# First layer: the last four output channels by token half, the second norm by token half, and the first feed-forward products in another order

### What does this kernel compute?

```python
def rms_norm(x, gain):
    xf = x.astype(jnp.float32)
    y = xf * lax.rsqrt(jnp.mean(xf * xf, axis=-1, keepdims=True) + EPS)
    return (y * gain.astype(jnp.float32)).astype(x.dtype)

def modulate(h, shift, scale):
    return h * (1 + scale) + shift

def swiglu(h, w1, w3, w2):
    return (jax.nn.silu(h @ w1) * (h @ w3)) @ w2
...
    for layer in range(DEPTH):
        ...
        x = x + mx[2] * (ox @ w_out[layer])
        tokens = modulate(rms_norm(x, norm2_g[layer]), mx[3], mx[4]).reshape(-1, d)
        if not last:
            ctx = ctx + mc[2] * (oc @ w_out[layer])
            hc2 = modulate(rms_norm(ctx, norm2_g[layer]), mc[3], mc[4])
            tokens = jnp.concatenate([hc2.reshape(-1, d), tokens], axis=0)
        i = layer // 2
        if layer % 2 == 0:
            y = swiglu(tokens, ffn_w1[i], ffn_w3[i], ffn_w2[i])
        else:
            y = moe_swiglu(tokens, router_w[i], moe_w1[i], moe_w3[i], moe_w2[i])
        x = x + mx[5] * y[tokens.shape[0] - b * n_lat:].reshape(b, n_lat, d)
        if not last:
            ctx = ctx + mc[5] * y[:b * n_ctx].reshape(b, n_ctx, d)
```

### What does the change do?

In the first layer the output channels 4 to 7 are multiplied for the context columns first (four products "woc"), and then for the latent columns. The second norm is taken for the context columns, with its own sum of squares and inverse root, between the latent products, and for the latent columns behind them. The first feed-forward step runs its products in the order h1, h2, h1 and h2 of the second column, h5, h3, h6, h7, h4; the latent sum of squares and its spread stand between these products. ScalarE modulates four of the latent tiles and VectorE the other four, and ScalarE copies the first products h1 out earlier.

```diff
--- before.py
+++ after.py
@@ -1332,7 +1332,43 @@
                         by_channel(("wo", l, 4 * n + c), kslot(where["wo", l, n]), c, oT, lo,
                                    ks=(2, 3) if l else range(DT))
                     fill_frees(("wo", l, n), ("wo", l, 4 * n + 3))
+                    if l == 0:
+                        out_project_by_half()
+                        return
                 norm(2 * l + 1, lo)
+
+            def squares_sum(key, ready, ts):
+
+                pe.wait_ge(*ready)
+                o = product(key)
+                for t in ts:
+                    ins = mm(o[:, t:t + 1], squares(1)[:, 0, t * P:(t + 1) * P], const("ones")[:, 0:1])
+                ins.then_inc(*filled(key))
+
+            def spread_root(key, ready, ts):
+
+                pe.wait_ge(*ready)
+                o = product(key)
+                for t in ts:
+                    ins = mm(o[:, t * P:(t + 1) * P], rstd[:, t:t + 1].to_broadcast([P, P]), ident)
+                ins.then_inc(*filled(key))
+
+            def out_project_by_half():
+
+                pe.wait_ge(*weights(("wo", 0, 1)))
+                w = kslot(where["wo", 0, 1])
+                for name, cols in (("woc", slice(0, CTX)), ("wo", slice(CTX, TOK))):
+                    for c in range(4):
+                        key = (name, 0, 4 + c)
+                        o = product(key)
+                        for k in range(DT):
+                            ins = mm(o[:, cols], w[:, k, c * P:(c + 1) * P], oT[:, k, cols], k == 0, k == DT - 1)
+                        ins.then_inc(*filled(key))
+                        if key == ("wo", 0, 4):
+                            squares_sum("ss_ctx", when("added_ctx", DT - 1), (0, 1))
+                        if key == ("wo", 0, 5):
+                            spread_root("rstd_ctx", when("root_ctx", 0), (0, 1))
+                fill_frees(("wo", 0, 1), ("wo", 0, 7))
 
             def ffn():
                 for half, (f0, f1) in enumerate(FF_PARTS):
@@ -1348,22 +1384,36 @@
                                     ins = mm(o[:, 0:CTX], a[:, k, w, :], x[:, k, :], k == 0, k == 3)
                                 ins.then_inc(*filled(key))
 
-                            for w1 in ((0, 1) if u == (0, 0) else () if u == (0, 1) else (w,)):
-                                for h, a in enumerate((a11, a12)):
-                                    if f == 0:
-                                        pe.wait_ge(*when("mod", (1, 4 * h + 3)))
-                                    quarter((f"h{h + 1}", (f, w1)), a, xblock(h, 0), w1)
+                            if u == (0, 0):
+                                pe.wait_ge(*when("mod", (1, 3)))
+                                quarter(("h1", (0, 0)), a11, xblock(0, 0), 0)
+                                squares_sum(("ss", 1), when("added_lat", DT - 1), (2, 3))
+                                pe.wait_ge(*when("mod", (1, DT - 1)))
+                                quarter(("h2", (0, 0)), a12, xblock(1, 0), 0)
+                                spread_root(("rstd", 1), when("inverse_root", 1), (2, 3))
+                                quarter(("h1", (0, 1)), a11, xblock(0, 0), 1)
+                                quarter(("h2", (0, 1)), a12, xblock(1, 0), 1)
+                                pe.wait_ge(*when("xcomb", 1))
+                                pe.wait_ge(*when("wcomb", (0, 1)))
+                                quarter(("h5", u), wcomb(0, 1), xcomb(1), 0)
+                                pe.wait_ge(*when("mod_act", 5))
+                                pe.wait_ge(*when("mod_late", 7))
+                                pe.wait_ge(*when("wcomb", (0, 4)))
+                                quarter(("h3", u), wcomb(0, 4), xblock(1, 1), 0)
+                                for name, i in (("h6", 2), ("h7", 3)):
+                                    pe.wait_ge(*when("xcomb", i))
+                                    pe.wait_ge(*when("wcomb", (0, i)))
+                                    quarter((name, u), wcomb(0, i), xcomb(i), 0)
+                                pe.wait_ge(*when("xcomb", 4))
+                                quarter(("h4", u), a22, xcomb(4), 0)
+                                continue
+                            for h, a in enumerate(() if u == (0, 1) else (a11, a12)):
+                                quarter((f"h{h + 1}", u), a, xblock(h, 0))
                             for name, i in (("h6", 2), ("h7", 3), ("h5", 1)):
-                                if u == (0, 0):
-                                    pe.wait_ge(*when("xcomb", i))
                                 pe.wait_ge(*when("wcomb", (f, i)))
                                 quarter((name, u), wcomb(f, i), xcomb(i))
-                            if u == (0, 0):
-                                pe.wait_ge(*when("xcomb", 4))
                             quarter(("h4", u), a22, xcomb(4))
                             pe.wait_ge(*when("wcomb", (f, 4)))
-                            if f == 0:
-                                pe.wait_ge(*when("mod_late", (1, DT - 1)))
                             quarter(("h3", u), wcomb(f, 4), xblock(1, 1))
                         fill_frees(("up", f), ("h3", (f, 1)))
                     if half:
@@ -1765,14 +1815,56 @@
                 for k in range(DT):
                     act.wait_ge(*when("normed", (n, k)))
                     if lo == 0:
-                        ins = fn(hT[:, k, 0:CTX], hT[:, k, 0:CTX], ACT.Identity,
-                                 bias=mod[:, k, 1:2], scale=mod[:, DT + k, 1:2])
-                        if n == 1:
-                            ins.then_inc(*mark("mod", (n, k)))
-                            continue
-                        step(ins)
+                        step(fn(hT[:, k, 0:CTX], hT[:, k, 0:CTX], ACT.Identity,
+                                bias=mod[:, k, 1:2], scale=mod[:, DT + k, 1:2]))
                     fn(hT[:, k, CTX:TOK], hT[:, k, CTX:TOK], ACT.Identity, bias=mod[:, k, 0:1],
                        scale=mod[:, DT + k, 0:1]).then_inc(*mark("mod", (n, k)))
+
+            def norm_by_half():
+
+                ctx_cols, lat_cols = slice(0, CTX), slice(CTX, TOK)
+                preload_sqrt()
+
+                def square(k, cols, ready, name, at):
+                    act.wait_ge(*ready)
+                    fn(squares(1)[:, k, cols], xT[:, k, cols], ACT.Square).then_inc(*mark(name, at))
+
+                def square_latents(k):
+                    square(k, lat_cols, drained(("wo", 0, k)), "square_lat", k)
+
+                mod = modv[0][:, 24:40, :]
+
+                def modulate(k, cols, s, name, at):
+                    fn(hT[:, k, cols], hT[:, k, cols], ACT.Identity, bias=mod[:, k, s:s + 1],
+                       scale=mod[:, DT + k, s:s + 1]).then_inc(*mark(name, at))
+
+                for k in range(4):
+                    square(k, slice(0, TOK), drained(("wo", 0, k)), "square", (1, k))
+                for k in range(4, DT):
+                    square(k, ctx_cols, drained(("woc", 0, k)), "square_ctx", k)
+                square_latents(4)
+                act.wait_ge(*full("ss_ctx"))
+                fn(root[:, 0:2], bank("ss_ctx")[:, 0:2], ACT.Sqrt, bias=eps, scale=1.0 / D).then_inc(*read("ss_ctx"))
+                square_latents(5)
+                act.wait_ge(*when("scales", (0, 1)))
+                for k in range(DT):
+                    if k == 4:
+                        square_latents(6)
+                    act.wait_ge(*when("normed_ctx", k))
+                    modulate(k, ctx_cols, 1, "mod", (1, k))
+                square_latents(7)
+                key = ("h1", (0, 0))
+                act.wait_ge(*full(key))
+                fn(first[0], bank(key)[:, 0:CTX], ACT.Copy).then_inc(*read(key))
+                key = ("ss", 1)
+                act.wait_ge(*full(key))
+                fn(root[:, 2:4], bank(key)[:, 2:4], ACT.Sqrt, bias=eps, scale=1.0 / D).then_inc(*read(key))
+                for k in (0, 1, 4, 5):
+                    act.wait_ge(*when("normed", (1, k)))
+                    modulate(k, lat_cols, 0, "mod_act", k)
+                key = ("h1", (0, 1))
+                act.wait_ge(*full(key))
+                fn(first[1], bank(key)[:, 0:CTX], ACT.Copy).then_inc(*read(key))
 
             def project(l):
                 lo = needed(l)
@@ -1971,10 +2063,10 @@
                     for f in range(f0, f1, 2):
                         for w in range(2):
                             u = (f, w)
-                            act.wait_ge(*full(("h1", u)))
                             if f:
+                                act.wait_ge(*full(("h1", u)))
                                 act.wait_ge(*drained(("h2", (f - 2, w)) if f > f0 else ("y6", (0, 2 + w))))
-                            fn(first[w], bank(("h1", u))[:, 0:CTX], ACT.Copy).then_inc(*read(("h1", u)))
+                                fn(first[w], bank(("h1", u))[:, 0:CTX], ACT.Copy).then_inc(*read(("h1", u)))
```

(119 more changed lines are left out.)

### What does the profiler show before the change?

One profiled execution on the slowest core, in us unless ns is written; L12 is line 12 of the kernel. 1 busy time (PEld: TensorE's weight loads), 2 busy tenths in 40 slices (PEclk: granted clock), 3 DMA queues, 4 the chain that ended last, 5 costly groups with the idle time before them and its releaser, 6 DMA issues.

```text
span 2109.1 us, 52874 instructions
## 1 busy us (share of the span) xinstructions
PE 1978.1 (94%) x23890; PEld 1332.0 (63%) x23890; DVE 664.9 (32%) x1508; ACT 353.5 (17%) x839; POOL 305.8 (14%) x273
## 2 busy tenths in 40 slices
PE   6999987889999999899879899899999999999996
PEld 3444557548888888766667666466655666666654
DVE  2043647335553555426475500110001010010102
ACT  3103635110000000213453300000000000000001
POOL 0932624000000000096351000000000000000000
PEclk9999999999999999999989899899999999999998
DMA  9223662521323222321202799999999999999995
GB/s 344 80 80 120 240 240 83 174 67 41 106 74 100 80 80 75 126 80 41 81 2 82 292 358 392 391 408 356 313 403 402 404 400 400 401 405 396 408 394 221
DMA packets 181548, 481.94 MB, mean 229 GB/s; under 512 B 11738, under 2 KB 48458, under 8 KB 181194
## 3 DMA queue, kind: packets, MB, share of 16 engines
q1 hardware_dynamic: 177008, 473.99, 60.0%
q0 software_dynamic: 768, 2.62, 0.4%
q10 hardware_dynamic: 3546, 1.91, 0.3%
HBM read 476.39 MB, written 2.10 MB: 227 GB/s over the span
## 4 chain that ended last, share of the span: by engine, by line
PE 72%; DMA 3%; DVE 2%; SPq 1%; ACT 1%; issue 1%; POOL 0%; DVEq 0%; ACTq 0%
PE bank L747 69%; DMA ring<-in_moe_w_dram 3%; PE bank L750 3%; SPq L700 1%; SPq L710 1%; ACT hT L1689 0%; ACT ring L1689 0%; DVE ring L2464 0%; DVE ring L2587 0%; DVE work L2154 0%; DVE ring L2355 0%; DVE ring L2503 0%; ACT L1689 0%; POOL ring L3085 0%; DVE hT L2154 0%
## 5 line engine op out<-in xcount | busy, mean ns | idle before, releaser
L747 PE MATMUL bank<-ring,hT 128*32 128x256 f32 (+1 forms) x10112 | 592.0, 380 | 6.6 <-DMA ring<-in_moe_w_dram 6.0
L747 PEld LDWEIGHTS bank<-ring,hT 128*32 128x32 f32 (+1 forms) x10112 | 357.5, 112 | 228.6 <-issue 20.5
L747 PE MATMUL bank<-hT,ring 128*128 128x256 f32 (+1 forms) x1392 | 438.4, 472 | 9.7 <-ACT hT L1689 4.6
L747 PE MATMUL bank<-ring 64*64 64x64 f32 (+5 forms) x3936 | 377.2, 289 | 32.8 <-issue 9.8
L747 PEld LDWEIGHTS bank<-hT,ring 128*128 128x128 f32 x1392 | 266.9, 194 | 167.8 <-issue 135.4
L747 PEld LDWEIGHTS bank<-ring 64*64 64x64 f32 (+3 forms) x3936 | 311.7, 158 | 86.2 <-issue 43.4
L747 PE MATMUL bank<-ring,gates 128*32 128x256 f32 x4928 | 278.6, 384 | 9.2 <-DMA ring<-in_moe_w_dram 9.1
L747 PEld LDWEIGHTS bank<-ring,gates 128*32 128x32 f32 x4928 | 159.4, 111 | 120.3 <-DMA ring<-in_moe_w_dram 13.0
L1689 ACT ACTIVATE gates<-bank 128x256 f32<-128x256 f32 (+3 forms) x144 | 61.1, 468 | 981.8 <-PE bank L750 520.0
L2957 DVE TENSOR_TENSOR gates<-gates,bank 128x512 f32<-128x512 f32 (+1 forms) x42 | 22.5, 571 | 415.6 <-PE bank L747 415.6
L3111 POOL DMA_INDIRECT table<-token_rows,moe_index x8 | 7.4, 928 | 705.2 <-PE bank L750 594.2
(11 more groups left out here) (237 smaller groups left out, 1380.0 us busy)
## 6 DMA issues: line engine op xcount, KB each, us to landing
ring<-in_moe_w_dram SPq DMA_DIRECT2D x304, 1024.0 KB, 17.6
ring<-in_ada_w_dram SPq DMA_DIRECT2D x24, 2048.0 KB, 8.4
ring<-in_moe_w_dram SPq DMA_DIRECT2D x64, 512.0 KB, 11.2
ring<-in_ffn_w_dram SPq DMA_DIRECT2D x22, 1024.0 KB, 7.9
ring<-in_w_in_dram SPq DMA_DIRECT2D x10, 2048.0 KB, 8.3
ring<-in_w_out_dram SPq DMA_DIRECT2D x4, 2048.0 KB, 8.3
ring<-in_ffn_w_dram SPq DMA_DIRECT2D x4, 1536.0 KB, 6.5
ring<-in_ffn_w_dram SPq DMA_DIRECT2D x4, 1280.0 KB, 5.8
```

The costliest lines, as they stand in the source:

```text
L747: return nc.tensor.matmul(o, w, x, start=start, stop=stop)
```

### What were the times without the change?

| what | before |
|---|---|
| median of 3 runs | 2113.76 us (2111.15 to 2117.59) |
| the profiled execution | 2111.06 us |
| its span | 2109.1 us |
| TensorE (PE) busy | 1978.1 us, 94% |
| VectorE (DVE) busy | 664.9 us, 32% |
| ScalarE (ACT) busy | 353.5 us, 17% |
| chain that ended last, TensorE's share | 72% |

### What was expected?

TensorE was taken as the only engine that matters: waits 7.8 us plus slow matmuls 2.8 us, 10.6 us, less about 0.6 us of new gaps, gave 2113.8 - 10 = 2103.8 us, range 2099.5 to 2108.5 us.

### Did it help?

Faster: a run takes 0.73% less time than it did.

The changed kernel takes 2095.98 us, the median of 6 runs (2092.39 to 2098.37); the kernel before took 2110.98 us in 6 runs (2109.04 to 2117.59). The ratio is 0.9927, with a 95% interval of 0.9914 to 0.9941: 0.0073 x 2111 = 15.4 us less.

The account below looks back on a forecast made before the run.

Parts of the forecast that it names:

- TensorE bounds the stretch, and the waits of 2.36, 0.56 and 3.25 us and the bank wait of 1.64 us go: First layer's output projection to second feed-forward step: only TensorE matters; its norm and bank waits, 7.8 us together, vanish.
- 32 slow matmuls, 9.83 us where 7.07 us is enough, cost 2.8 us: The 32 matmuls after the second norm's waits would take 7.07 us instead of 9.83, saving 2.8 us.
- The sum in the stretch is 10.6 us less 0.6 us of new gaps: Waits 7.8 us plus slow matmuls 2.8 us make 10.6 us; new gaps before h3 and h6 return about 0.6.
- TensorE is full behind the stretch and the loads hang on its progress, so what is won there reaches the end: Behind the changed stretch TensorE is 100% busy for 100 us, so 10 us saved should reach the end.
- So the whole gain is 10 us: Whole kernel: the stretch's saving is the entire gain, 2113.8 - 10 = 2103.8 us.
- The strongest way to the other side: First feed-forward step: VectorE becomes the chain, four 3 us waits plus slow 2.8 us, 2118 us; slower had chance 0.03.
- The level: Whole kernel: the starting time from which the forecast subtracted its 10 us, 2113.8 us.

### Why was the prediction right and wrong?

The main cause of the measured gain is that TensorE no longer stands idle, nor runs at half its clock, between the first layer's output projection and its second feed-forward step: that stretch went from 85.31 to 73.38 us, 11.93 us of the 15.4 us. With this gain alone (the changed kernel, with the second layer's products put back on their old banks) the ratio to the kernel before is 0.9949 (0.9934 to 0.9964), 10.8 us. The rest is a side effect: the split norm makes six more products, so that most products behind take another of the eight banks. With the second layer's products put on these new banks and nothing else changed in the kernel before, the ratio is 0.9983 (0.9972 to 0.9995), 3.6 us. There the second layer's mixer has one wait of 1.84 us in place of one of 2.82 us, and TensorE spends less time at its lower clock (granted 0.95 on average instead of 0.93).

- *TensorE bounds the stretch, and the waits of 2.36, 0.56 and 3.25 us and the bank wait of 1.64 us go.* Right. The trace after has TensorE busy for 73.32 of 73.38 us.
- *32 slow matmuls, 9.83 us where 7.07 us is enough, cost 2.8 us.* Right. With TensorE kept busy by idle matmuls (their results are not used) in the three waits of the kernel before, the granted clock of the stretch rose from 0.94 to 1.00 and the stretch lost 2.72 us. The size fits in part by luck: the 32 matmuls lost 1.99 us of it (they took 7.84 us with a wait of 0.40 us among them), and 0.68 us was lost by the slow spread of the inverse root, which the prediction did not count. The Trainium skill says in "TensorE: Matmul & The Clock Gate", Part 1, that the throttled state is TensorE's default and activity releases it. The trace agrees: filling the waits alone kept the clock up.
- *The sum in the stretch is 10.6 us less 0.6 us of new gaps.* Too small by two. The new gaps came out as allowed, before h5 and h3 rather than h3 and h6: the matmul starts show about 0.55 us lost. But the sum left out the second bank wait of 0.35 us, and that the matmuls for the sum of squares and its spread, 1.05 + 1.84 us before, now take 0.36 + 0.44 + 0.39 + 0.44 = 1.63 us from their start to the start of the next: another 1.3 us. That makes 11.6 of the 11.93 us; the rest is not divided further.
- *TensorE is full behind the stretch and the loads hang on its progress, so what is won there reaches the end.* Right as far as it went: with 28 idle matmul calls (12.08 us) put behind the stretch of the changed kernel, 12.5 us of the gain went away, known to some 3 us either way.
- *So the whole gain is 10 us.* This is the step that failed. It put what happens behind the stretch at nothing but an earlier start. The diff adds products, the banks are dealt out in turn by one counter for the whole program, and so the first score products of the second layer's window attention no longer got the bank that VectorE was still reading. That mixer took 279.8 to 281.9 us in every profile with the old banks (four kernels) and 272.0 to 275.5 us in every one with the new (four kernels), whichever norm they had. With the old banks put back the changed kernel would be at 0.9949 x 2110.98 = 2100.2 us, just inside the range of 2099.5 to 2108.5 us, by less than the 3 us or so to which that ratio is known.
- *The strongest way to the other side: VectorE's twice as many half-width instructions become the chain, with waits at h5, h3, h6 and h7 and the clock falling again.* It did not come: the gaps there were 0.42 and 0.40 us. The order of the products is what kept it away. With the old order and the split norm, TensorE waited 3.42 us for VectorE's second activation sum, the 32 matmuls behind took 10.18 us, and the stretch 79.53 us.
- *The level.* The forecast counted from 2113.76 us, the median of three runs; six gave 2110.98 us. That took another 2.8 us off the absolute time, though the ratio alone would have carried it out of the range: 0.9927 x 2113.76 = 2098.3 us against a lower bound of 2099.5.

What stays open: why the new banks help the second layer's mixer by 4.8 us in one kernel and 7.8 us in another. Up to the window attention's first transposes, behind these score products, both save the same 2.7 us. Behind them TensorE idles nearly as long in both (26.2 and 27.0 us, and 27.0 us before), and the difference is time at the lower clock, which varies from run to run; how the banks bring it about is not shown. The 41.94 us between that mixer and the first expert gate, in the one profile of the changed kernel, is the clock too: TensorE idles 4.26 us there, as in the changed kernel with the 28 idle calls added (35.99 us), but is busy for 37.68 us against 31.73, with a granted clock of 0.50 from 1175 to 1185 us. Why it fell there is not known.

### What carries over to other kernels?

When buffers or banks are dealt out by one running counter, a change in the number of uses anywhere moves every later product to another bank: before a gain or loss far behind an edit is believed or explained away, put the counter back in one run and move it alone in another. Price a wait of TensorE with the slow matmuls behind it; here a wait of 3.42 us was followed by 3.1 us of slow matmuls, and one of 2.8 us by 1.7 us in one kernel and by none in another. And where a norm stands between two matmul stages, taking it by token half gives only half without products ordered by when their inputs come: the split with the early copies gave 5.8 us of the stretch, and with the order 11.9.

### What did the runs show of the hardware that was not expected?

In the kernel before the clock fell in the small matmuls behind waits of 2.36 and 0.56 us (granted 0.58 there, then 0.50, the 1.2 GHz level, through the wait of 3.25 us and up to 476 us). In the kernel with the split norm and the old order it fell near the end of a single wait of 3.42 us (0.90 in the wait, 0.50 in the 5.92 us of matmuls behind it). 32 matmuls of 256 columns then took 9.83 and 10.18 us instead of 7.07. The same 32 matmuls, behind the same three waits and with nothing changed before them, took 8.63 us in another execution, so the price of such a fall is not fixed. And 5 to 9 us in the second layer's mixer, with the same matmuls, came and went with the banks, more of it in time at the lower clock than in waits: TensorE's busy time there fell from 249.99 to 246.89 us with the bank counter moved alone, and the idle time from 29.78 to 28.04 us (279.77 - 249.99 and 274.93 - 246.89). The Trainium skill says in "Trainium Kernel Development and Optimization", Best Practices, that consistent bubbles can mean that SBUF or PSUM ran out. Here no bubble was consistent: one wait of 2.82 us at one product came of a bank still being read, and it went when the products took other banks (a wait of 1.84 us at a later product came instead).
